# Rotations of a latent-attention layer shared with GpSimd, its first scores and its output products moved

## What was changed

VectorE keeps only the exchange of halves of each of the five rotations; GpSimd does the two products and the sum, in three pairs of buffers in place of two, and the splits of the rotated result come one step later in the order of ScalarE and VectorE. The scores of the first two heads are computed ahead of the last step of keys and values, with the masking and the exponentials of head 0 there too. The first six products of output tiles 0 and 1 are issued within head steps 14 to 17, in banks 4 and 5. The functions `negated_scores` and `exponentials` hold the code that stood in the two `softmax_step` functions.

```diff
-        def halves(t):
-
-            return bank[t % 4][:, 0:T], bank[t % 4][:, T:2 * T]
+        EARLY = {("mo", 0): 4, ("mo", 1): 5}
+
+        def wide_bank(stage, j):
+
+            return bank[EARLY.get((stage, j), (TILE0[stage] + j) % 4)]
+
+        def halves(stage, j):
+
+            return wide_bank(stage, j)[:, 0:T], wide_bank(stage, j)[:, T:2 * T]
...
-            return [un[:, 4608 + T * (2 * (r % 2) + j):4608 + T * (2 * (r % 2) + j + 1)] for j in range(2)]
+            return [un[:, 1536 + T * (2 * (r % 3) + j):1536 + T * (2 * (r % 3) + j + 1)] for j in range(2)]
...
+            def early(stage, x, ready, k0, k1):
+
+                s = SLOT0[stage]
+                pe.wait_ge(lo_done, s + 2)
+                for k in range(k0, k1):
+                    ready(k)
+                    for j in range(2):
+                        ins = mm2(wide_bank(stage, j), wt((s + j) % R, k * P), x[:, k], k == 0, k == KT - 1)
+                        if k == KT - 1:
+                            ins.then_inc(prod, 1)
+
+            def square_stage(ph, x, ready, bank_free, begun=0):
                 stage = PHASE[ph]
-                kt_outer(stage, x, ready, bank_free=bank_free)
+                if begun:
+                    early(stage, x, ready, begun, KT)
+                else:
+                    kt_outer(stage, x, ready, bank_free=bank_free)
...
             s0, t0 = SLOT0["ukv"], TILE0["ukv"]
             for s in range(4):
+                if s == 3:
+                    pe.wait_ge(g("qn_lo"), KT)
+                    pe.wait_ge(g("rp_lo"), 2)
+                    pe.wait_ge(g("kn_lo"), 1)
+                    pe.wait_ge(g("pt_lo"), NH)
+                    sm_scores(0, NH, [mla_parts(h) for h in (0, 1)])
...
-            spin(12, bank[5][:, 0:T])
-            pe.wait_ge(g("qn_lo"), KT)
+            def o_ready_mla(k):
+                pe.wait_ge(g("o_lo"), KT + k + 1)
+
+            MO_STEP = {MH - 2: (0, 1), MH - 1: (1, 2), MH: (2, 4), MH + 1: (4, 6)}
+            spin(12, bank[6][:, 0:T])
             pe.wait_ge(g("rp_lo"), 5)
-            pe.wait_ge(g("pt_lo"), NH)
-            for t in range(-2, MH + 2):
-                if t == 0:
-                    pe.wait_ge(g("v_lo"), 16)
+            pe.wait_ge(g("v_lo"), 16)
+            for t in range(MH + 2):
                 if t % 2 == 0 and t + 2 < MH:
-                    pe.wait_ge(g("kn_lo"), t // 2 + 2)
                     sm_scores(t // 2 + 1, NH, [mla_parts(h) for h in (t + 2, t + 3)])
+                if t in MO_STEP:
+                    if t == MH - 2:
+                        pe.wait_ge(g("t_done"), 2 * (NH + MH - 2))
+                    early("mo", X, o_ready_mla, *MO_STEP[t])
...
-            square_stage(4, X, lambda k: pe.wait_ge(g("o_lo"), KT + k + 1), (g("pt_lo"), NH + MH))
+            square_stage(4, X, o_ready_mla, (g("pt_lo"), NH + MH), begun=6)
...
+            def rotate(r):
+
+                x, y = rot_buf(r)
+                po.wait_ge(g("shuffled"), r + 1)
+                po.tensor_tensor(x, x, cosb[:, :], ALU.mult).then_inc(g("rot_cos"), 1)
+                po.tensor_tensor(y, y, sinb[:, :], ALU.mult).then_inc(g("rot_sin"), 1)
+                po.wait_ge(g("rot_cos"), r + 1)
+                po.wait_ge(g("rot_sin"), r + 1)
+                po.tensor_tensor(x, x, y, ALU.add).then_inc(g("rot_done"), 1)
...
+                if n == 8:
+                    po.wait_ge(g("sin_done"), 2)
+                    for r in range(5):
+                        rotate(r)
                 power(3 + n)
...
-                if t < heads:
-                    act.wait_ge(g("t_done"), 2 * (base + t + 1))
-                    if t >= 2:
-                        act.wait_ge(g("turned"), base + t - 1)
-                    elif base == 0:
-                        act.wait_ge(g("sp_lo"), NH - 1 + t)
-                    for b, c0, c1 in ((0, 0, P), (1, P, A3)):
-                        act.activation(at[4 + t % 2][:, c0:c1], at[t % 2][:, c0:c1], ACT.Exp, scale=-1.0,
-                                       bias=st[:, t % 2, b:b + 1],
-                                       accum_out=st[:, t % 2, 4 + b:5 + b]).then_inc(g("exp_done"), 1)
-                    if base == 0:
-                        act.activation(st[:, t % 2, 6:8], st[:, t % 2, 0:2], ACT.Exp,
-                                       bias=sinkb[:, t:t + 1]).then_inc(g("exp_done"), 1)
+                if t < heads and not (base and t == 0):
+                    exponentials(t, base)
...
-                rot_hi(s)
+                if s >= 1:
+                    rot_hi(s - 1)
                 act.wait_ge(prod, ev("uq", 3 * s + 2))
-                if s >= 1:
-                    act.wait_ge(g("rp_lo"), s)
+                if s >= 2:
+                    act.wait_ge(g("rp_lo"), s - 1)
                 act.copy(rot_buf(s + 1)[0], acc_tile("uq", 3 * s + 2)).then_inc(g("qr_in"), 1)
                 if s == 1:
                     for c in (3, 4):
                         c_hi(c)
-            rot_hi(4)
             t0 = TILE0["ukv"]
             for s in range(4):
                 hi(SLOT0["ukv"] + s + 3)
...
                     n = 2 * s + u
                     act.wait_ge(prod, ev("ukv", 4 * s + u))
                     act.copy(arh[:, MK + T * n:MK + T * (n + 1)], acc_tile("ukv", 4 * s + u)).then_inc(g("kn_hi"), 1)
+                if s < 2:
+                    rot_hi(3 + s)
+                if s == 3:
+                    exponentials(0, NH)
...
-            def rotate(r):
+            def exchange(r):
 
                 x, y = rot_buf(r)
-                v.stream_shuffle(y, x, [(i + RD // 2) % RD for i in range(RD)]).then_inc(own, 1)
-                v.wait_ge(own, tick())
-                v.tensor_tensor(x, x, cosb[:, :], ALU.mult).then_inc(own, 1)
-                tick()
-                v.tensor_tensor(y, y, sinb[:, :], ALU.mult).then_inc(own, 1)
-                v.wait_ge(own, tick())
-                v.tensor_tensor(x, x, y, ALU.add).then_inc(g("rot_done"), 1)
+                if r >= 3:
+                    v.wait_ge(g("rp_lo"), r - 2)
+                v.stream_shuffle(y, x, [(i + RD // 2) % RD for i in range(RD)]).then_inc(g("shuffled"), 1)
...
-            v.wait_ge(g("sin_done"), 2)
-            rotate(0)
+            exchange(0)
...
-                rot_lo(s)
+                if s >= 1:
+                    rot_lo(s - 1)
                 if s == 1:
                     for c in (3, 4):
                         c_norm(c)
                 lo(SLOT0["uq"] + s + 3)
                 v.wait_ge(g("qr_in"), s + 1)
-                rotate(s + 1)
+                exchange(s + 1)
                 if s == 1:
                     for c in (3, 4):
                         c_lo(c)
-            rot_lo(4)
             for s in range(4):
+                if s == 3:
+                    negated_scores(0, NH)
                 for u in range(2):
                     n = 2 * s + u
                     split_lo(g("kn_hi"), g("kn_lo"), n, MK + T * n, acc_tile("ukv", 4 * s + u))
                 lo(SLOT0["ukv"] + s + 3)
+                if s < 2:
+                    rot_lo(3 + s)
```

More of the change, by code:

```diff
@@ L736, in evac_sem @@
                 return g("res_done"), 8 * ph
-            def square_stage(ph, x, ready, bank_free):
+            def early(stage, x, ready, k0, k1):
[8 more added lines that the diff above has]
+            def square_stage(ph, x, ready, bank_free, begun=0):
                 stage = PHASE[ph]
-                kt_outer(stage, x, ready, bank_free=bank_free)
+                if begun:
+                    early(stage, x, ready, begun, KT)
+                else:
+                    kt_outer(stage, x, ready, bank_free=bank_free)
                 sm, c0 = evac_sem(ph)
@@ L1024, in _, with mla_parts @@
                     ins.then_inc(prod, 1)
+            def mla_parts(h):
+                po = HD * (h % 2)
+                return [(two(MQ + T * (h // 2), po, po + HD), two(MK + T * (h // 2), po, po + HD)),
+                        (two(MQR + T * (h // 4), po, po + HD), two(MKR + T * (h // 2 % 2), po, po + HD))]
             s0, t0 = SLOT0["ukv"], TILE0["ukv"]
             for s in range(4):
+                if s == 3:
[4 more added lines that the diff above has]
+                    sm_scores(0, NH, [mla_parts(h) for h in (0, 1)])
                 pe.wait_ge(lo_done, s0 + s + 1)
@@ L1281, in half @@
                     act.wait_ge(prod, 4 * i + (e0 + j + 1))
-                    act.copy(tmp[j], halves(TILE0[f"gu{f}"] + j)[1]).then_inc(g("half_copied"), 1)
+                    act.copy(tmp[j], halves(f"gu{f}", j)[1]).then_inc(g("half_copied"), 1)
                 def body(i):
@@ L1511, in softmax_step, with exponentials @@
                     act.copy(part[:, n % 2, P:A4], turn_bank(base, n)[:, 0:A3]).then_inc(g("pt_hi"), 1)
-                if t < heads:
-                    act.wait_ge(g("t_done"), 2 * (base + t + 1))
-                    if t >= 2:
-                        act.wait_ge(g("turned"), base + t - 1)
```

(43 more changed lines are left out.)

## The computation

```python
def rope(x, positions):
    half = x.shape[-1] // 2
    ...
    return jnp.concatenate([x1 * cos - x2 * sin, x2 * cos + x1 * sin], axis=-1)

def mla_mixer(h, positions, w_down, q_norm, w_uq, kv_norm, w_ukv, w_o):
    down = h @ w_down
    ...
    q = (rmsnorm(c_q, q_norm) @ w_uq).reshape(B_, S, 16, 64 + 32)
    q_nope, q_rope = q[..., :64], rope(q[..., 64:], positions)
    kv = (rmsnorm(c_kv, kv_norm) @ w_ukv).reshape(B_, S, 16, 64 + 64)
    k_nope, v = kv[..., :64], kv[..., 64:]
    k_rope = rope(k_rope, positions)
    return mla_attention(q_nope, q_rope, k_nope, k_rope, v) @ w_o
    ...
    s = (jnp.einsum('bqhd,bshd->bhqs', qn_blk, k_nope)
         + jnp.einsum('bqhr,bsr->bhqs', qr_blk, k_rope)) * scale
    s = jnp.where(key_pos[None, :] <= q_pos[:, None], s, -jnp.inf)
    p = jax.nn.softmax(s, axis=-1)
    return jnp.einsum('bhqs,bshd->bqhd', p, v)
```

## Where the time went without the edit

| what | before |
| --- | --- |
| time, median of 3 runs | 957.96 us |
| time of the profiled execution, and its span | 958.5 us, 956.5 us |
| TensorE, VectorE, ScalarE, GpSimd busy | 928.2, 714.1, 549.0, 52.3 us |
| first query product | 666.80 us |
| last product of keys and values | 701.2 us |
| first transposes of the heads | 706.89 us |
| first product of the output projection | 738.66 us |
| granted TensorE clock, 680 to 684 us and 692 to 696 us | 0.71 and 0.59 |

### Profiler output for the unedited kernel

How to read it: one execution, slowest core, us unless ns; L and a number is a source line. 1 busy time by engine, 2 the same in 40 slices (tenths; PEclk the granted TensorE clock), 3 DMA queues, 4 the chain that set the end, 5 groups by cost and what they waited for, 6 DMA issues and landing times.

```text
span 956.5 us, 17950 instructions
## 1 busy us (share of the span) xinstructions
PE 928.2 (97%) x6261; PEld 844.7 (88%) x6261; DVE 714.1 (75%) x1405; ACT 549.0 (57%) x1099; POOL 52.3 (5%) x53
## 2 busy tenths in 40 slices
PE   6999999999999999899999999999799999999997
PEld 5999998888899999898888888889788888888887
DVE  4999767888865576677888887567978888888552
ACT  4793566656544465856665655445567665655442
POOL 1046300000000010000000000001000000000000
PEclk9999999999999999969999999999899999999999
DMA  8443436666656556302666665665320566666661
GB/s 232 126 125 101 151 110 177 185 199 194 183 156 191 174 159 194 100 2 67 198 181 193 193 192 169 182 190 162 119 87 2 154 198 177 194 189 187 184 187 48
DMA packets 275603, 148.50 MB, mean 155 GB/s; under 512 B 5993, under 2 KB 273242, under 8 KB 275546
## 3 DMA queue, kind: packets, MB, share of 16 engines
q1 hardware_dynamic: 274618, 146.02, 52.7%
q0 software_dynamic: 608, 1.52, 0.6%
q10 hardware_dynamic: 320, 0.20, 0.1%
HBM read 146.39 MB, written 1.06 MB: 154 GB/s over the span
## 4 chain that ended last, share of the span: by engine, by line
PE 70%; issue 20%; DVE 5%; ACT 3%; DMA 1%; POOL 0%; ACTq 0%; POOLq 0%; DVEq 0%
PE bank L505 25%; PE bank L504 11%; PE bank L488 9%; PE bank L489 8%; PE bank L490 8%; PE bank L495 2%; PE bank L507 1%; DVE wlo L1630 1%; PE bank L515 1%; PE bank L923 1%; DMA un<-in_pre_mix_norm 1%; PE bank L563 1%; DVE x L2162 1%; ACT x L1511 0%; PE bank L604 0%
## 5 line engine op out<-in xcount | busy, mean ns | idle before, releaser
L505 PE MATMUL bank<-x,whi 128*128 128x512 f32 x1177 | 404.0, 396 | 0.0
L504 PE MATMUL bank<-x,wlo 128*128 128x256 f32 x1036 | 289.7, 280 | 0.0
L1630 DVE TENSOR_TENSOR wlo<-raw,whi 128x1024 fp32r<-128x1024 f32 (+3 forms) x184 | 203.1, 1120 | 72.2 <-ACT whi L1176 72.2
L505 PEld LDWEIGHTS bank<-x,whi 128*128 128x128 f32 x1177 | 211.3, 188 | 40.0
L1176 ACT CAST whi<-raw 128x1024 fp32r<-128x1024 f32 (+3 forms) x184 | 175.2, 964 | 57.2 <-PE bank L490 34.2
L504 PEld LDWEIGHTS bank<-x,wlo 128*128 128x128 f32 x1036 | 195.4, 189 | 6.3
L1781 DVE TENSOR_TENSOR wlo<-raw,whi 128x1024 fp32r<-128x1024 f32 x108 | 131.9, 1221 | 24.1 <-ACT whi L1265 24.1
L488 PE MATMUL bank<-x,whi 128*128 128x256 f32 (+1 forms) x421 | 123.3, 293 | 5.6 <-DVE ar L2260 5.3
L489 PE MATMUL bank<-x,whi 128*128 128x256 f32 (+1 forms) x421 | 121.2, 288 | 0.0
L490 PE MATMUL bank<-x,wlo 128*128 128x256 f32 (+1 forms) x421 | 121.1, 288 | 0.0
L505 PE MATMUL bank<-ar,whi 128*128 128x512 f32 x330 | 115.5, 398 | 0.0
(11 more groups left out here) (235 smaller groups left out, 1442.0 us busy)
## 6 DMA issues: line engine op xcount, KB each, us to landing
raw<-in_ffn_w_gate SPq DMA_DIRECT2D x44, 512.0 KB, 4.5
raw<-in_ffn_w_up SPq DMA_DIRECT2D x44, 512.0 KB, 4.4
raw<-in_ffn_w_down SPq DMA_DIRECT2D x32, 448.0 KB, 4.3
raw<-in_w_gate SPq DMA_DIRECT2D x22, 512.0 KB, 4.7
raw<-in_w_up SPq DMA_DIRECT2D x22, 512.0 KB, 4.4
raw<-in_w_in SPq DMA_DIRECT2D x20, 512.0 KB, 3.8
raw<-in_even_w_in SPq DMA_DIRECT2D x18, 512.0 KB, 4.7
raw<-in_ffn_w_down SPq DMA_DIRECT2D x16, 512.0 KB, 4.5
```

Source lines behind the costliest of these rows:

```text
L504: pe.matmul(o[:, 0:T], w[1], x[:, 0], start=False, stop=False, skip_group_check=True)
L505: ins = pe.matmul(o[:, 0:2 * T], w[0], x, start=first, stop=last, skip_group_check=True)
L1630: ins = v.tensor_tensor(l_, x, h_.bitcast(F32), ALU.subtract)
```

## Timing with the edit

The kernel now needs 0.66% less time.

The changed kernel takes 950.76 us (median of 4 runs, 950.65 to 952.64) against 957.32 us for the kernel before on the same chip: ratio 0.9934, 95% interval 0.9922 to 0.9946. The profiled execution took 950.86 us, with a span of 948.9 us.

What follows compares the result with a forecast made beforehand. VectorE was taken to bound the projections. Gains of 6 (rotations), 0.9 (early scores) and 1 (output products) sum to 7.9 us; with half a microsecond allowed for delayed transposes, 957.96 - 7.5 gives 950.4 us, range 946.5 to 955.0.

Steps and rivals of the forecast that it cites:

- VectorE sets the pace of the projections: Two projection stages: TensorE stands 5.3 us in three waits for VectorE's splits of results in the accumulator banks.
- Taking three of VectorE's four steps away per rotation gives 6 us back: Projections: three steps take 1.21 us per rotation, near 6 us over five; small stalls stay, 6 us counted back.
- GpSimd needs 1.0 us per operation, 3.1 to 3.3 per rotation, and just keeps up: Query steps: GpSimd's rotation time set against TensorE's 3.2 us for the 27 products of one step.
- The other way: GpSimd slows beside a busy VectorE: Rival: rotations take 5 us, five 25 us, ScalarE is held among the values; 960 us; slower by over 0.2%: chance 0.09.
- About 3 us of the stalls are the clock: Projections: after the pauses, clocks of 0.71 and 0.59 in two stretches cost about 3 us more; some 8.5 in all.
- Early scores: 1.65 us moved, 0.9 net: Scores take 1.65 us of TensorE among the values, removing the same from the heads' start and the first exponentials wait.
- Output products: idle time of the tail less a new wait, 1 us net: Last head steps: products fill about 1.6 us of idle tail and bring a 0.6 us wait for the last pair.

## Looking back

### Why the prediction was right in its time and half right in its reason

The forecast was 950.4 us; measured were 950.76. The kernel became 0.66% faster, and the main cause is not the move to GpSimd but the order: the rotated results are read one step later, which by itself takes 3.5 us off the projections. The move to GpSimd adds 0.4 us to that in the traces, 3.9 us for the rotation part. About 0.8 us net come from the early scores and about 1.2 us from the output products in the tail. With the rotation part alone the time behind the projections stayed as before; with the other two parts alone it fell as in the whole change.

- *"VectorE sets the pace of the projections."* This held for the query steps: up to the start of the fifth exchange of halves VectorE was busy 19.55 of 20.14 us in the kernel before. From there to the end of the projections it was busy 11.26 of 14.46 us only, and a chain set the pace: ScalarE stood 3.15 us in program order for the fifth rotation's result, its next copies out of the banks stood behind that wait, and TensorE stood 2.86 us. That wait is in ScalarE's rows of the trace before; the prediction read only TensorE's and VectorE's. Reading the results one step later removed it: with that alone, every rotation still on VectorE, the projections fell from 34.60 to 31.07 us, 2.77 of the 3.53 us behind the fifth exchange, and the kernel took 954.53 us, ratio 0.9971.
- *"Taking three of VectorE's four steps away per rotation gives 6 us back."* This is the step that failed. With the three steps on GpSimd and the result read one step later, VectorE's busy time in the projections was 29.15 us against 30.81 before, 1.66 less, because its other operations grew beside GpSimd. The projections took 30.68 us and the kernel 953.1 us, ratio 0.9961, which is not clear of the 0.9971. With GpSimd doing the arithmetic and the result read at once, the projections rose to 40.44 us and the kernel took 961.13 us, although VectorE was busy 5.1 us less: ScalarE then stood 14.3 us for rotations in place of 8.2.
- *"GpSimd needs 1.0 us per operation, 3.1 to 3.3 per rotation, and just keeps up."* It was quicker where it works undisturbed, 0.73 us per operation; a rotation took 2.6 to 3.3 us in the changed kernel, and it kept up: ScalarE waited for it only 1.7 us in all.
- *"The other way: GpSimd slows beside a busy VectorE."* The mechanism was there, and it cost most on the other engine. GpSimd's operations grew from 0.73 to at most 1.48 us, and no rotation took 5 us; pairs of VectorE's weight splits grew from 1.28 us to between 1.8 and 2.4, and 3.4 of the 5.1 us taken off VectorE came back. With the rotation cut to 8 columns the kernel took 948.75 us, ratio 0.9907; with full products added on GpSimd that nobody reads, 951.67 us, ratio 0.9941. The projections took 28.45 us with the first and 32.11 with the second, against 32.40 for the change: less load on VectorE was worth 3.7 us more there as long as no work on GpSimd took it back. The Trainium skill, in "SBUF — State Buffer", section "Who interferes with whom", says that a VectorE instruction with two SBUF inputs contends with a GpSimd instruction that reads SBUF, and that one with a single SBUF input outside the two-port modes does not. The trace agrees: 1.28 became 2.37 us for two SBUF operands, while two splits with one operand in a bank stayed at 0.74 us.
- *"About 3 us of the stalls are the clock."* This held in kind. The granted clock over the projections was 0.90 before and 1.00 after, and TensorE's busy time there fell from 29.25 to 26.32 us with the rotation part alone, 2.9 us. The clock fell in the kernel before behind waits of TensorE of 1.78 and 2.86 us, to products every 0.21 us in place of 0.12; in the changed kernel, with waits of 1.14, 1.43 and 1.70 us, it did not fall there.
- *"Early scores: 1.65 us moved, 0.9 net."* This held: with them the projections take 1.72 us more (32.40 against 30.68), and the way to the first transposes 2.56 less: 0.84 net.
- *"Output products: idle time of the tail less a new wait, 1 us net."* This held: from the first transposes to the next norm's sums the time fell by 1.22 us, and the new wait for the last pair is 0.2 us, not 0.6. With the early scores and the output products alone the kernel took 954.91 us, ratio 0.9975; no run has one of them without the other.

So the sum of the terms, 7.9 us, was 6.0 in the traces, and the whole difference lies in the projections (6 against 3.9). That the time still came within half a microsecond of the forecast is in part luck: half a microsecond had been taken off the sum for delays, and the repeated runs of the kernel before have a median of 957.32 us, 0.64 below the one that the forecast started from.

What stays open: how much of the 3.5 us of the later reading is the shorter waits themselves and how much the clock, which was granted at 0.95 over the projections in place of 0.90. In that trace TensorE waited 1.9 us less and was busy 1.6 us less, but no run held the clock fixed.

### What to carry to other kernels

Before work is moved to an idle engine, read who waits for its result in program order: reading the result one step later, with one more buffer, gave most of the projections' gain here without moving any work, and moving the work without it made the kernel slower. Read the load of an engine in parts of a stage too: here VectorE's was 97% in one part and 78% in the next, and the limits of the two differed. Count the receiving engine's work as a cost for its neighbour: with both operands in SBUF, pairs of VectorE's weight splits took up to 1.85 times as long beside GpSimd, while splits that read a bank kept their time. To leave VectorE only such work at that moment may therefore pay; no run here tried it. Products put into waits of a tail can be worth no more than those waits, less the wait that they leave at the end.

### What the runs showed of the hardware that was not expected

- GpSimd's 256-column float32 product took 0.72 to 0.74 us in four of the five rotations whose results were read at once, where VectorE stood idle or read a bank or a single operand, and up to 1.48 us beside VectorE's weight splits in the changed kernel. The 1.0 us read from the kernel before is a mean of 0.74 to 1.55 us in another stage, and no price for this one.
- With GpSimd at work, VectorE's time in the projections was 25.7 us where the engines took turns and 29.2 us where they worked side by side, for the same instructions.
- With the arithmetic on GpSimd and the result read at once, the granted clock was 0.50, the lower of the two levels, through whole stretches of 4 us (680 to 684 us, behind 4 us in which TensorE was busy for 1.35), so a wait in the projections was paid a second time afterwards: TensorE issued 21 products in those 4 us, against 36 in 4 us at a granted clock of 1.00.
